# Three changes of order ahead of the row gather of a two-block transformer kernel

**Trace summary.** The page is one execution under the profiler, slowest core; times in us unless marked ns, Lnnn a source line. Parts: engine busy times, 40 slices in busy tenths (PEclk is TensorE's granted clock), DMA queues, the critical chain, the costliest instruction groups (busy, mean ns, idle before and its releaser), DMA issues.

```text
span 1193.8 us, 13458 instructions
## 1 busy us (share of the span) xinstructions
PE 1064.1 (89%) x4938; PEld 710.6 (60%) x4938; DVE 822.4 (69%) x1893; ACT 427.6 (36%) x895; POOL 292.7 (25%) x260
## 2 busy tenths in 40 slices
PE   5999999998999986787787887777899999999997
PEld 3799977654444442333233333323499979999986
DVE  5698856767777778789887455555565777888843
ACT  3545623312332232212222111111365654656631
POOL 0000001355354442444544444444000000000000
PEclk8999999999999998888989899999899998999999
DMA  9976594999999999999999999999674342654530
GB/s 377 427 326 274 241 405 153 395 397 422 421 421 421 421 421 422 421 421 419 422 421 421 421 422 421 422 422 422 253 282 152 124 177 88 231 198 163 204 141 36
DMA packets 47878, 389.39 MB, mean 326 GB/s; under 512 B 5442, under 2 KB 5826, under 8 KB 7236
## 3 DMA queue, kind: packets, MB, share of 16 engines
q0 software_dynamic: 36864, 268.45, 54.4%
q1 hardware_dynamic: 10948, 120.07, 25.7%
HBM read 387.45 MB, written 1.05 MB: 325 GB/s over the span
## 4 chain that ended last, share of the span: by engine, by line
PE 55%; DMA 29%; DVE 10%; ACT 3%; issue 1%; POOL 1%; SPq 1%; DVEq 0%; POOLq 0%
DMA ring<-in_uv,idx 24%; PE ps L1421 18%; PE ps L1781 17%; PE ps L1907 5%; DMA ring<-in_w_ada 4%; DVE ring L1235 3%; PE ps L1632 2%; PE ps L1579 2%; PE ps L1837 2%; PE ps L1443 2%; PE ps L1649 1%; ACT L730 1%; DVE ring L886 1%; PE ps L1472 1%; PE ps L1489 1%
## 5 line engine op out<-in xcount | busy, mean ns | idle before, releaser
L1781 PE MATMUL ps<-ring,probT 128*128 128x512 f32 x1020 | 497.9, 635 | 99.6 <-ACT probT L735 99.6
L1235 DVE CUSTOM_DVE_ANT_0 ring<-h2t,ring 128x1024 f32<-128x1024 f32 x255 | 308.9, 1223 | 169.7 <-DMA ring<-in_uv,idx 169.4
L1781 PEld LDWEIGHTS ps<-ring,probT 128*128 128x128 f32 x1020 | 200.4, 202 | 347.3 <-issue 203.8
L488 POOL DMA_INDIRECT ring<-in_uv,idx x255 | 291.5, 1143 | 340.9 <-PE ps L1781 276.6
L1421 PE MATMUL ps<-util_r,ring_r 128*128 128x256 f32 x1312 | 218.7, 284 | 0.7 <-DVE util_r L1207 0.7
L1421 PEld LDWEIGHTS ps<-util_r,ring_r 128*128 128x128 f32 x1312 | 183.3, 191 | 2.3 <-issue 1.1
L875 DVE TENSOR_TENSOR ring_r<-ring,ring_r 128x1024 fp32r<-128x1024 f32 x134 | 157.7, 1220 | 30.5 <-ACT ring_r L504 30.3
L730 ACT ACTIVATE prob<-prob 128x2 f32<-128x2 f32 (+2 forms) x94 | 19.2, 204 | 366.7 <-DVE prob L1235 366.6
L504 ACT ACTIVATE ring_r<-ring 128x1024 fp32r<-128x1024 f32 x134 | 134.0, 1051 | 43.0 <-DMA ring<-in_w_in 19.6
L1421 PE MATMUL ps<-h_r,ring_r 128*128 128x256 f32 x704 | 125.4, 281 | 0.0
L735 ACT ACTIVATE probT<-ct,prob 128x128 f32<-128x128 f32 x256 | 85.1, 392 | 73.7 <-DVE prob L1241 71.5
(11 more groups left out here) (214 smaller groups left out, 985.3 us busy)
## 6 DMA issues: line engine op xcount, KB each, us to landing
ring<-in_w_in SPq DMA_DIRECT2D x13, 2048.0 KB, 13.6
ring<-in_w_up SPq DMA_DIRECT2D x11, 2048.0 KB, 7.9
ring<-in_w_ada SPq DMA_DIRECT2D x7, 2048.0 KB, 9.8
ring<-in_w_down SPq DMA_DIRECT2D x6, 2048.0 KB, 7.9
ring<-in_w_ada SPq DMA_DIRECT2D x8, 1024.0 KB, 16.4
ring<-in_w_out SPq DMA_DIRECT2D x4, 2048.0 KB, 8.1
ring<-in_w_q SPq DMA_DIRECT2D x3, 2048.0 KB, 11.3
ring<-in_w_br SPq DMA_DIRECT2D x2, 2048.0 KB, 12.4
```

What stands on the lines that cost most here:

```text
L488: e.indirect_dma_start(out=row_buf[n], out_offset=None, in_=uv, in_offset=bass.IndirectOffsetOnAxis(ap=idx[:, tt, k:k + 1], axis=0)).then_inc(
L1235: e.tensor_tensor_reduce(u, h2t[:, tt, :], u, 1.0, 0.0, ALU.mult, ALU.add, av[:, tt, n % 128:n % 128 + 1]).then_inc(*made.put(("dot", n)))
L1781: ins = e.matmul(acc[half][:, :], diag[:, n % 8, :], row_buf[n][:, D + half * 512:D + (half + 1) * 512], start=(k == 0), stop=(k == 127))
```

**Old kernel.**

- median of three runs: 1189.33 us (1188.95 to 1195.73)
- the profiled execution, its own time: 1195.73 us
- span of the profile: 1193.8 us
- busy: PE, DVE, ACT, POOL: 89%, 69%, 36%, 25%
- gather's queue, share of 16 DMA engines: 54.4%
- 2 MB load of `w_in` (median of 13), of `w_ada` (of 7), issue to landing: 13.6 us, 9.8 us

**Computes.**

```python
mod = silu(c) @ w_ada + b_ada
shift1, scale1, gate1, shift2, scale2, gate2 = split(mod, 6)
h = rmsnorm(x, g_mix) * (1 + scale1) + shift1
proj = h @ w_in                      # pool 512, q, k, v 512 each, gates 2048
attn = attention(q, k, v)            # 8 heads of 64, causal, rope
pooled = pool_mixer(u_pool)
merged = sigmoid(g_pool) * (pooled @ w_branch_pool) + sigmoid(g_attn) * (attn @ w_branch_attn)
x = x + gate1 * (merged @ w_out)
h2 = rmsnorm(x, g_ffn) * (1 + scale2) + shift2
# every token picks 128 of 16384 experts: scores, two top-16, softmax g
x = x + gate2 * sum_k(g[k] * gelu(h2 . u_tab[e[k]]) * v_tab[e[k]])
...
# second block: attention, convolutional feed-forward
```

**Patch.** Three moves in the order of three engines' lists. ScalarE takes the high parts of quarters 24 and 25 (chunk 6 of `w_in`) ahead of the first heads' exponentials, and not after the second pair's. VectorE takes the low parts of quarters 34 and 35 and the low parts of the attention output after `ada(10)` and the second modulation. TensorE takes the second half of a transposition ahead of the first head's expert scores.

```diff
-        beside_one = {1: range(24, 28), 4: range(28, 32), 5: (32, 33), 6: (34, 35)}
+        beside_one = {1: (26, 27), 4: range(28, 32), 5: (32, 33), 6: (34, 35)}
...
             act.wait_ge(made, ("ada", 6, 3))
             copy_unit(unit("in", 4, 0), gates[:, 0:2, :])
+            split_high(24, 25)
...
             four_low("xp", range(4))
-            split_low(*range(32, 36))
-            four_low("xy", range(4))
+            split_low(32, 33)
             ada(10)
             modulation2()
+            split_low(34, 35)
+            four_low("xy", range(4))
...
             turned_h2(0, 0)
+            turned_h2(0, 4)
             tile_scores(0, 0)
-            turned_h2(0, 4)
```

**Predicted.** TensorE's unbroken work from 86 to 203 us, then the gather that keeps the DMA engines full, were taken as the bound. Delays of 3.2 + 1.4 + 0.3 = 4.9 us gave 1194 us, range 1188.5 to 1198.5.

**Effect.** Slower: a run takes 0.51% more time than it did.

The changed kernel took 1196.95 us (median of 20 runs, 1193.74 to 1203.29) against 1191.11 us before (median of 20, 1188.95 to 1196.07): ratio 1.0051, interval 1.004 to 1.0062, so about 6.1 us slower (4.8 to 7.4). Its profile spans 1198.6 us against 1193.8; the profiled execution itself took 1200.46 us (before 1195.73), so both profiles come from executions some 4 us above their medians.

What follows compares the result with a forecast made beforehand.

Steps and rivals of the forecast that it cites:

- nothing can be gained, and a gap is carried to the end: TensorE from 86 to 203 us: its own pieces back to back, so moves only open gaps, which the following gather carries on.
- ScalarE's move costs 3.2 us: First heads' attention: ScalarE waits for chunk 6 until near 92 us, exponentials start at 94 not 87.24; 3.2 us in all.
- The first part of the 3.2: TensorE's transposes of the first heads' normalised scores: exponentials and normalising last until 96.5, so these end 1.8 us late.
- The second part, 1.4 us of waiting for ScalarE's copies: Before the first values: ada(7) slips to 96.5, the turned copies end near 104.0, values would be ready at 102.6; 1.4 us.
- VectorE's move costs 1.4 us: Middle of the pool branch: quarter 34's low part lasts until 147.9, TensorE wants it at 146.45; costs 1.4 us.
- TensorE's move, a half transposition ahead of the first expert scores, costs 0.3 us: Before the expert scores: 0.44 us of transposing fills a gap of 0.13, so the first index comes 0.3 us later.

**Why the prediction was right, and where its terms were off.**

The forecast was 1194 us, 4.9 us slower than the 1189.33 us then known, within 1188.5 to 1198.5. The kernel came out 6.1 us slower (1196.95 against 1191.11 us, ratio 1.0051, interval 1.004 to 1.0062). The direction and the chain of causes were right; the largest term was half of what it should have been. That the total came so near is in part luck: by the first gather the delay was 8.35 us in the profiles and not 4.9, and some 2 us of it did not reach the medians.

**The main cause is that ScalarE waits for a load ahead of work that TensorE needs.** Two splits of `w_in` were put ahead of the first heads' exponentials, and their source, chunk 6, could be used only from 92.40 us, where the exponentials used to start at 87.24. They started at 95.72, and TensorE, which transposes what comes of them, stood still for 3.27 us. With this one move alone the kernel took 1195.2 us (ratio 1.0051, interval 1.0034 to 1.0068), and the first gather started at 204.96 in place of 198.93 us. With the same move and the chunk loaded one place sooner (in use at 85.45) it started at 200.28 and the ratio fell to 1.0013 (0.9995 to 1.0031); with the same two splits directly behind the exponentials it started at 198.91. It is the load, and the place in the list.

The Trainium skill says in "Perfetto Trace Analysis", section "Tensor Engine Instruction (MATMUL, LD_WEIGHTS)", that ScalarE and VectorE take their instructions strictly in order. The trace agrees: VectorE had masked the first scores by 88.1 us, so that the exponentials could have started, and ScalarE did nothing from 85.5 to 92.40.

**Step: nothing can be gained, and a gap is carried to the end.** Right up to the gather: TensorE's pieces stood back to back from 86 to 203 us before, the new pauses and what they slowed down made the first gather 8.35 us late, and the last of 256 gathers was still 7.98 us late. By the end the two profiles differ by 4.8 us and the medians by 5.8. In the profiles the rest goes with the granted clock: before, 0.76 from 854 to 875 us, after, 0.84 in the 21 us that answer to it, and the first 48 products of the second block took 8.05 and 6.61 us. Whether the 2 us between gather and medians have that cause in every run stays open.

**Step: ScalarE's move costs 3.2 us. It cost 6.3**, by the start of the first values, which is the first heads' product with v (107.02 and not 100.74). The landing of chunk 6 came out as forecast (near 92, measured 92.38), but by luck, as two errors cancelled. The forecast had the load go out at 82 us, when ScalarE had copied what TensorE made of chunk 3, and take 9.8 us. It went out at 80.17, right behind another load of 2 MB, and took 12.2 us; put ahead of that load, it took 7.5.

The first part of the 3.2, 1.8 us until TensorE has transposed the first heads' normalised scores, came to 4.3 (the next products start at 99.38 and not 95.07). Left out of the sum was the load of the exponential's table, 1.28 us, which used to lie in a pause and now stood behind the splits; the splits ended 0.4 us later than forecast; and the transposes themselves ran slower after the pause (0.88 us for the last three, where all six took 0.81 before).

The second part, 1.4 us of waiting for ScalarE's copies of these transposes, did not show; in its place the 48 products between took 7.64 us and not 5.67 by the chain, 2.0 us more, at a mean granted clock of 0.67 from 97 to 107 us, and hid that wait. When TensorE was kept busy through its pause with 32 products that nobody uses, the clock stayed at 1.00, the 48 products took 5.9 us as before (7.99 in the changed kernel, in the same view), a wait of 1.14 us for the copies came out, and the first values started some 1.1 us sooner than in the changed kernel. So the forecast wait was real, and the steps that failed were to leave out the table's load and to price TensorE's pause by its own length alone.

The Trainium skill gives in "ScalarE: Activation LUTs", section "What ACT_TABLE_LOAD costs", about 1283 ns for the load of a table and about 1380 ns more for a drain. The trace agrees on the first with 1.28 us; the second does not show here, as the splits ended at 94.40, the load ran from 94.42 to 95.70, and the exponential began at 95.72.

**Step: VectorE's move costs 1.4 us.** Right in kind and near in size: TensorE's pause in the middle of the pool branch, for the low part of quarter 34, was 1.71 us in the changed kernel, and the branch ended 2.0 us later than the first move explains. With VectorE's move alone the pause was 0.55 us, and the kernel took 1192.81 us (ratio 1.0025, interval 1.0008 to 1.0041). The size of the pause goes with the load of `ada(10)`, which landed 8.71 us after its issue in the one and 7.55 in the other.

**Step: TensorE's move, a half transposition ahead of the first expert scores, costs 0.3 us.** The expert scores did start 0.30 us later against the turns of x ahead of them (6.23 us behind and not 5.93), but, no longer split off by a wait, they took 0.45 us in place of 0.68. The first gather lost under 0.1 us, and TensorE's own list came out 0.37 us shorter at the next queries (16.98 us behind the turns of x and not 17.35). This term had the wrong size and was small.

**What to carry to other kernels.**

Before moving an instruction forward in an engine's list, look up when its input lands, not when its engine is free: here 2 us of work moved into idle time cost 6 us, because the input came 5 us after the work behind it was ready. If such a move is wanted, place it behind the work that others wait for (no delay up to the gather here) or move its load too (4.7 of 6.0 us came back). A pause that is forced on TensorE should be priced with the slower products behind it, 2.0 us here behind a pause of 3.3, less what other waits would have taken in that time anyway, so that filling the pause gave back only some 1.1 us.

**What the runs showed of the hardware that was not expected.**

A short pause of TensorE in the middle of dense work was paid twice. After 3.27 us of standing still the mean granted clock from 97 to 107 us was 0.67, and from 99 to 102 us it was 0.50: there the engine was at the lower of its two levels, 1.2 of 2.4 GHz. With ScalarE's move alone it was 0.83 from 97 to 107 us, and 48 products took 6.64 us; with 32 products put into the pause, whose results are thrown away, it was 1.00. The Trainium skill names these two levels in "TensorE: Matmul & The Clock Gate", section "What's actually happening", the lower for an idle engine, the upper for a busy one; the trace agrees.

The clock after a pause was not the same from run to run. Before the first scores near 86 us TensorE paused for 2.68, 2.19 and 2.56 us in three of the kernels (VectorE's move alone, ScalarE's move with its load first, ScalarE's move alone); from 86 to 95 us the granted clock was then 0.81, 0.83 and 1.00, for work whose order no edit changes. And from the start of the last gather to the end the profiles of these kernels took between 355.2 us (1187.4 less 832.15) and 362.4 us (1193.8 less 831.39), with the same instructions there. A single span does not settle a difference of a few us here. The start of the first gather tells more, but in two of these profiles 1.4 and 1.9 us of its delay came from the stretch near 86 us, so it is read together with what stands ahead of it.
